# Two MLP activation pairs stored as two halves, and three sums of squares moved in TensorE's order

### What does this kernel compute?

```python
def first_block(...):
    ...
        h2 = rms_norm(x) * (1.0 + sc2) + sh2
        x = x + g2 * (jnp.square(jax.nn.relu(h2 @ w_ff1[l])) @ w_ff2[l])   # 1024 -> 4096 -> 1024
    return rms_norm(x, final_norm_w)

def second_block(x, ...):
        xn = rms_norm_2(x, attn_norm_g[l])
        ...
        h = causal_dwconv(hn @ w_ffn_up[l], conv_w[l], conv_b[l])
        h_gate, h_val = h[..., :D_FF_2], h[..., D_FF_2:]
        x = x + (jax.nn.silu(h_gate) * h_val) @ w_ffn_down[l]              # 2816 -> 1024
    return rms_norm_2(x, final_norm_g)
```

### What was edited?

The tiles `ff_pair` and `glu_pair` hold all hi tiles in a first half and all lo tiles in a second, where each hi stood beside its lo. The matmul of 512 columns therefore reads two runs of 256 columns (32 KB apart for `ff_pair`, 22 KB for `glu_pair`) where it read one of 512. The first sum of squares after `ff2` moves from behind panel 0 of unit 3 to behind panel 3 of unit 2, five panels earlier; that of tiles 4 and 5 moves one panel earlier. At the end, tile 6 moves to tile 7, and a `keep_clock` matmul stands between.

```diff
-        ff_pair = at("ff_pair", 72, [FF_TILES, 2, T], F32R)
-        ff_hi, ff_lo = ff_pair[:, :, 0], ff_pair[:, :, 1]
+        ff_pair = at("ff_pair", 72, [2, FF_TILES, T], F32R)
+        ff_hi, ff_lo = ff_pair[:, 0], ff_pair[:, 1]
...
-        glu_pair = at("glu_pair", 72, [GLU_TILES, 2, T], F32R)
-        glu_hi, glu_lo = glu_pair[:, :, 0], glu_pair[:, :, 1]
+        glu_pair = at("glu_pair", 72, [2, GLU_TILES, T], F32R)
+        glu_hi, glu_lo = glu_pair[:, 0], glu_pair[:, 1]
...
-                        mm(bank, hi, flat(x_pair[:, k_at]), start=first and k == 0, stop=False,
+                        mm(bank.rearrange("p (a t) -> p a t", a=2), hi, x_pair[:, :, k_at], start=first and k == 0, stop=False,
                            skip_group_check=True)
...
-                    if (u, kk) == (3, 0):
+                    if (u, kk) == (2, 3):
                         mean_square(2, (0,), True)
-                    if (u, kk) == (3, 3):
+                    if (u, kk) == (3, 2):
                         mean_square(2, (4, 5), True)
...
-            mean_square(4, (4, 5, 6))
-            mean_square(4, (7,))
+            mean_square(4, (4, 5))
+            keep_clock(1)
+            mean_square(4, (6, 7))
             keep_clock(1)
             row_of(5)
```

### What does the profiler show before the change?

How to read it: one execution, slowest core, us unless ns; L and a number is a source line. 1 busy time by engine, 2 the same in 40 slices (tenths; PEclk the granted TensorE clock), 3 DMA queues, 4 the chain that set the end, 5 groups by cost and what they waited for, 6 DMA issues and landing times.

```text
span 946.9 us, 18120 instructions
## 1 busy us (share of the span) xinstructions
PE 932.2 (98%) x7000; PEld 869.6 (92%) x7000; DVE 706.3 (75%) x930; ACT 544.7 (58%) x746; POOL 113.1 (12%) x90
## 2 busy tenths in 40 slices
PE   8999999999999999999999999999999999999997
PEld 4799999999999889999999888899888999999886
DVE  5947788899999968557566546589976698877664
ACT  4366656666766665455555435467675676666442
POOL 0100200044755400000000002003200000000010
PEclk8999999999999999999999999999999999999998
DMA  9944555577667756553656666445433355555661
GB/s 334 365 174 134 176 180 182 179 231 242 217 220 243 243 178 216 182 161 135 185 186 181 195 186 188 125 147 179 129 117 112 112 180 197 189 187 180 197 203 45
DMA packets 73417, 175.49 MB, mean 185 GB/s; under 512 B 5440, under 2 KB 30416, under 8 KB 73360
## 3 DMA queue, kind: packets, MB, share of 16 engines
q1 hardware_dynamic: 72384, 172.39, 56.2%
q0 software_dynamic: 368, 1.31, 0.4%
q10 hardware_dynamic: 608, 1.00, 0.3%
HBM read 173.63 MB, written 1.05 MB: 184 GB/s over the span
## 4 chain that ended last, share of the span: by engine, by line
PE 86%; DVE 8%; DMA 2%; issue 2%; ACT 1%; SPq 0%; DVEq 0%
PE proj_ps L1589 19%; PE proj_ps L1591 18%; PE proj_ps L1590 18%; PE proj_ps L1607 11%; PE proj_ps L1609 5%; DVE w_lo L915 3%; DVE mod_acc L927 3%; PE proj_ps L1649 1%; DMA raw<-in_panels 1%; PE proj_ps L1650 1%; PE proj_ps L1651 1%; PE aux L1960 1%; PE aux L1677 1%; PE aux L1664 1%; DMA mod_first<-in_panels 1%
## 5 line engine op out<-in xcount | busy, mean ns | idle before, releaser
L915 DVE TENSOR_TENSOR w_lo<-raw,w_hi 128x1024 fp32r<-128x1024 f32 x276 | 351.3, 1290 | 151.7 <-ACT w_hi L460 151.1
L460 ACT CAST w_hi<-raw 128x1024 fp32r<-128x1024 f32 x276 | 286.7, 1047 | 219.0 <-PE proj_ps L1591 103.4
L1589 PE MATMUL proj_ps<-act_hi,w_hi 128*128 128x256 f32 x1280 | 365.6, 286 | 0.0
L1591 PE MATMUL proj_ps<-act_hi,w_lo 128*128 128x256 f32 x1280 | 362.8, 283 | 0.0
L1590 PE MATMUL proj_ps<-act_lo,w_hi 128*128 128x256 f32 x1280 | 362.7, 283 | 0.0
L1589 PEld LDWEIGHTS proj_ps<-act_hi,w_hi 128*128 128x128 f32 x1280 | 246.1, 192 | 4.0 <-issue 2.4
L1590 PEld LDWEIGHTS proj_ps<-act_lo,w_hi 128*128 128x128 f32 x1280 | 246.2, 192 | 0.8
L1591 PEld LDWEIGHTS proj_ps<-act_hi,w_lo 128*128 128x128 f32 x1280 | 246.1, 192 | 0.0
L1607 PE MATMUL proj_ps<-ff_pair,w_hi 128*128 128x512 f32 x256 | 90.7, 399 | 0.0
L1609 PE MATMUL proj_ps<-ff_pair,w_lo 128*128 128x256 f32 x256 | 71.9, 281 | 0.0
L1607 PE MATMUL proj_ps<-glu_pair,w_hi 128*128 128x512 f32 x176 | 62.2, 398 | 0.0
(11 more groups left out here) (327 smaller groups left out, 1503.5 us busy)
## 6 DMA issues: line engine op xcount, KB each, us to landing
raw<-in_panels SPq DMA_DIRECT2D x308, 512.0 KB, 4.1
mod_first<-in_panels SPq DMA_DIRECT2D x16, 512.0 KB, 10.9
xres<-in_x_t SPq DMA_DIRECT2D x2, 512.0 KB, 6.6
out_t<-tmp_a SPq DMA_DIRECT2D x4, 256.0 KB, 2.1
wst<-in_ws_t POOLq DMA_DIRECT2D x1, 512.0 KB, 3.7
bs_sb<-in_bs_rows POOLq DMA_DIRECT2D x1, 512.0 KB, 4.5
level_sb<-in_levels ACTq DMA_DIRECT2D x1, 512.0 KB, 4.8
cols<-in_cols SPq DMA_DIRECT2D x1, 267.0 KB, 3.2
```

What stands on the lines that cost most here:

```text
L460: nc.scalar.copy(w_hi[:, s, :], raw[:, s, :]).then_inc(hi_done, 1)
L915: tt(out=w_lo[:, s, :], in0=raw[:, s, :], in1=w_hi[:, s, :].bitcast(F32), op=ALU.subtract).then_inc(taken, 1)
L1589: mm(dst, hi, xh, start=first and k == 0 and nt % 2 == 0, stop=False, skip_group_check=True)
L1591: ins = mm(dst, lo, xh, start=False, stop=last and k == ks - 1, skip_group_check=True)
```

### How fast was the old version?

| what | value |
|---|---|
| time, median of three runs | 946.3 us (945.9 to 948.59) |
| the profiled execution: its time, its span | 948.59 us, 946.9 us |
| TensorE busy with matmuls | 932.2 us, 98% |
| VectorE, ScalarE, GpSimd busy | 706.3, 544.7, 113.1 us |
| pairs of `ff2` (L1607 and L1609, 256 of each) | from 521.1 to 614 us of the span |
| pairs of `down` (176 of each) | from 874.3 to 936.9 us |

### What was expected?

The prediction took TensorE to bound the kernel where the change acts. It summed 946.3 + 2.7 (wait) + 1.0 (clock) + 0.2 (end) to about 950.2 us and predicted 950.0 us, between 946.5 and 953.0 us.

### Faster or slower?

Run time went up by 0.54%.

The changed kernel takes 952.95 us (median of 7 runs, 951.67 to 955.31); the kernel before takes 948.59 us in the runs beside it (median of 7, 945.9 to 950.13). The ratio is 1.0054, 95% interval 1.0035 to 1.0075: slower by about 5.1 us (0.0054 x 948.6), between 3.3 and 7.1 us. The two medians lie 4.4 us apart.

The account below looks back on a forecast made before the run.

Parts of the forecast that it names:

- The wait: At the moved sum of squares behind panel 3 of unit 2 in `ff2`: TensorE stands still for GpSimd's weighted sum, 2.7 us.
- the base of the sum: Whole kernel before the change: 946.3 us, the time to which the forecast losses were added.
- the price of the clock: At the moved sum in `ff2`: the granted clock could fall, partly inside the wait itself, costing some 1 us.
- a lull: TensorE standing still at the moved sum can cost clock, as after sums ahead of 424 us, where it fell to 0.50.
- The layout: Pairs of both down projections: only addresses change, same 432 pairs and 768 columns each, so price zero.
- The fear, or hope: Split layout, 432 pairs: a few nanoseconds a pair either way; 7 ns faster each would give 3.0 us, leaving 946.2 us.
- The end: After the last pair: root about 0.5 us later, fuller clock giving back perhaps 0.2 to 0.4 us; net 0.2 us.

### Why the prediction found the cause and missed the size

**Main cause: a wait for GpSimd's weighted sum, with the clock it takes along.** The changed kernel is slower by about 5.1 us (0.54%). The early place in unit 2 of `ff2` asks for a sum that GpSimd finishes only 2.8 us later. TensorE, which nothing else delays there, stands still for 2.76 us, and the clock then runs at 0.50 (1.2 GHz) for five pairs, 1.55 us more. With nothing but the sums of `ff2` moved in the kernel before, the time was 953.6 us and the ratio 1.0058; with those sums put back in the changed kernel the ratio was 1.0000.

**The wait: right.** It was forecast at 2.7 us, from where panel 3 ends and where GpSimd's last add ends; it measured 2.76 us. A wait of an engine without slack could be read off before any build.

**The steps that failed: the base of the sum, and the price of the clock.** The forecast added 2.7 us for the wait, 1.0 us for the clock and 0.2 us for the end to a base of 946.3 us. That makes 950.2 us; it named 950.0 us and gave no reason for the 0.2 us left off. The changed kernel measured 952.95 us, 2.95 us more.

The base is the larger miss. 946.3 us was a median of three runs that lie 2.7 us apart, and by chance a low one. The kernel before has a median of 948.59 us in the seven runs beside the changed kernel, and of 947.75 us in 29 later runs, so the absolute forecast was low by 1.5 to 2.3 us from the start. Against these bases 950.0 us means a loss of only 1.4 to 2.3 us, far under the measured one. Three such runs were too thin a base for a forecast of 3.7 us.

The clock was right in kind and priced too low. A fall to half clock had been seen elsewhere in the kernel, and one here, "partly inside the wait itself", was to cost some 1 us. No part of it fell inside the wait: it began about 0.5 us after the wait's end, so five pairs ran at half clock in full. That cost 1.55 us by the pairs' starts, and 1.5 us by the run whose wait was filled with three matmuls that nobody reads and whose clock stayed at 1.00. The Trainium skill, "TensorE: Matmul & The Clock Gate", section "HAM oscillation — how this bites in real kernels", describes waits between bursts of matmuls (for transfers, in its example) that send the array back to half rate. This trace shows the same kind of fall, with a granted clock of 0.50 behind a 2.76 us wait for GpSimd.

That the clock would fall here at all was in part luck. The forecast took it from a fall at 424 to 428 us of the kernel before, and called the stretch ahead of that a lull. But TensorE does not wait there: it is busy with twenty one-column matmuls for 2.29 us, from 421.86 us on. In the profiled execution of the changed kernel the same matmuls (from 421.18 us on) leave the clock at 1.00. In `ff2`, both profiled executions with the empty wait show the fall, and with the wait filled it stays away although the eight one-column matmuls are still there.

**The layout: right.** It was priced at zero. With the new layout and the old places of the sums, the pairs' medians were 398 and 281 ns as before and `ff2` took 93.0 us as before. The fear, or hope, of some nanoseconds a pair from reading two runs has no support.

**The end: not settled.** It was put at a net 0.2 us, a later root against a fuller clock. The changed kernel took 4.51 us from the first sum of squares to the first scaled tile, the kernel before 4.30 us; but the same old end took 4.52 us in the kernel with only the sums moved, so the agreement with 0.2 us may be luck.

**What stays open.** Traced, the terms are 2.76 + 1.55 - 0.3 us in `ff2` and at most 0.2 us at the end, 4.0 to 4.2 us. The ratio of the runs says 5.1 us, with 3.3 to 7.1 us as its interval. The difference lies inside the interval, and nothing here says whether it is more than chance.

### What carries over to other kernels?

When work is moved earlier in the queue of an engine that does not wait there, look up when each of its inputs is ready, the last one above all: here the first sum was in time, the second 2.8 us late. Count a wait on TensorE with the clock it takes (2.76 us of standing cost 4.3 us), and if it can't be avoided, weigh filling it: three matmuls that nobody reads saved 1.5 us of `ff2`, but asking two panels later saved all of it. And take the base of a forecast from more runs than three, when they lie as far apart as the effect is large.

### What did the hardware show that was not expected?

**GpSimd's adds took far longer beside VectorE's subtracts.** Timeline of the changed kernel: the sum after the first mixer with the VectorE rows beside it, then the first three of the four adds in `ff2` and the VectorE rows beside those:

```profile
414.32 1.29 POOL L427 TENSOR_TENSOR tmp_b<-tmp_b 128x512 f32<-128x512 f32 x1 [86.81 <-ACT tmp_b L483]
415.69 0.73 POOL L428 TENSOR_TENSOR tmp_b<-tmp_b 128x256 f32<-128x256 f32 x1
```

```profile
415.62 0.88 DVE L1006 SCALAR_TENSOR_TENSOR xres<-proj_ps,modc,xres 128x256 f32<-128x256 f32 x2 [1.83 <-PE proj_ps L1591]
...
419.64 1.23 DVE L915 TENSOR_TENSOR w_lo<-raw,w_hi 128x1024 fp32r<-128x1024 f32 x1 [0.22 <-ACT w_hi L460]
```

```profile
572.51 1.30 POOL L427 TENSOR_TENSOR tmp_b<-tmp_b 128x512 f32<-128x512 f32 x1 [156.08 <-ACT tmp_b L483]
573.89 1.74 POOL L428 TENSOR_TENSOR tmp_b<-tmp_b 128x256 f32<-128x256 f32 x1
575.59 2.25 POOL L427 TENSOR_TENSOR tmp_a<-tmp_a 128x512 f32<-128x512 f32 x1
```

```profile
573.80 6.79 DVE L915 TENSOR_TENSOR w_lo<-raw,w_hi 128x1024 fp32r<-128x1024 f32 x4 [2.75 <-ACT w_hi L460]
```

The add of 128x256 takes 0.73 us beside VectorE instructions that read one tensor from PSUM (`proj_ps`), and 1.74 us beside the subtract of `raw` and `w_hi`; that of 128x512 takes 1.30 us while VectorE stands idle, and 2.25 us beside the subtracts. Four subtracts beside the adds take 6.79 us, where one alone takes 1.23 us. The four adds lasted 579.51 - 572.51 = 7.0 us; at 1.30 and 0.73 us each they would take about 4.1 us, an estimate from these rows by which the weighted sum would have been ready at about 576.6 us, about when TensorE asks for it. That was not tried. The Trainium skill, "SBUF — State Buffer", section "Who interferes with whom", says that a VectorE instruction with two inputs in SBUF contends with a GpSimd instruction that reads SBUF; these rows agree.

**The clock fell once more between `ff2` and `down`, in this execution alone.** Windows of the changed kernel behind sixteen one-column matmuls of the second block, which had started at 702.93 us:

```profile
706.00:707.00 1.00, 1.00 (x6) 0.82 (x5) 0.96 (x2) 0.55 (x1) 0.00 (x0) 0.68 1.01 418
707.00:708.00 1.00, 1.00 (x4) 0.79 (x3) 0.96 (x3) 0.98 (x2) 0.00 (x0) 0.50 0.63 115
```

In the profiled executions of the kernel before and of all four experiments the clock stayed at 1.00 behind the same matmuls. It cost this one execution about 1.5 us (the stretch from the last pair of `ff2` to the first of `down` took 261.7 against 260.2 us) and is no part of the 4.0 to 4.2 us above. Ahead of `ff2` the falls differ as well: at 226 to 230 us in the kernel before alone, at 262 to 266 us in the changed kernel alone, and near 424 us in every profiled execution but that of the changed kernel. Such falls in one execution and not in another may be one source of the spread between runs; that was not tried.

**Pairs start every 0.3535 or every 0.3466 us.** Both steps occur in both kernels at a granted clock of 1.00; the shorter one was seen only behind a break in the run of pairs. What sets it is open.
